# A masked-score product moved from TensorE to VectorE, with several steps reordered, in a two-layer hybrid decoder kernel

### Which function is being tuned?

```python
def forgetting_attention(q, k, v, f_logit):          # 16 heads of 64
    ...
    c = jnp.cumsum(jax.nn.log_sigmoid(f_logit.astype(f32)), axis=1).transpose(0, 2, 1)
    def block(j):                                    # 128 queries
        ...
        s = jnp.einsum('bhqd,bhkd->bhqk', qb, kh) + cb[..., :, None] - c[:, :, None, :]
        s = jnp.where(kpos[None, :] <= qpos[:, None], s, -jnp.inf)
        return jnp.einsum('bhqk,bhkd->bhqd', jax.nn.softmax(s, axis=-1), vh)
    ...

def token_mixer(xn, ...):
    lru_in, fox_qkv, fox_f, ml_qkv, ml_if, ml_o, gate_in = split_columns(xn @ w_in)
    ya = rg_lru(causal_depthwise_conv(lru_in, conv_w, conv_b), wa, ba, wx, bx, lam)
    ...
    yb = forgetting_attention(...)
    ...
    yc = mlstm_mixer(...)                            # 8 heads of 128
    g = jax.nn.sigmoid(gate_in + gate_b).reshape(B, S, N_BRANCHES, D_MODEL)
    merged = g[:, :, 0] * (ya @ w_br_lru) + g[:, :, 1] * (yb @ w_br_fox) + g[:, :, 2] * (yc @ w_br_mlstm)
    return merged @ w_out

def reference(x, ...):
    for l in range(DEPTH):                           # 2 layers
        xn = rms_norm(x, norm1_w[l])
        x = x + token_mixer(xn, ...)
        hn = rms_norm(x, norm2_w[l])
        x = x + peer_ffn(hn, ...)                    # product keys, 128 * 128 experts
    return rms_norm(x, final_norm_w)
```

### What was edited?

Six things are done, all in the token mixer but the last:

- In FQ the causal mask is no longer added by a product of the identity with the mask (and the two GpSimd copies that set up its operands go). VectorE adds it to the diagonal 128 x 128 block in PSUM, waits for itself, and then takes the negated maximum of the row.
- In FQ's order, each Y step follows its last V step at once, and the two score blocks of the next round stand ahead of the V steps. VectorE's low part of the round before moves from score 5 to score 2, and the low keys from scores 2 and 3 to 3 and 4.
- In MQ the second transpose of a table block moves ahead of the second decay mask, and the third ahead of the first weighing. For the last heads, the low parts of the earlier rounds stand between the steps of the normalisation, and TensorE takes the last two terms of two projections alternately.
- ScalarE evicts the first half of the values before the tanh and the exponential of the LRU's second half.
- The last two blocks turned ahead come before the first half of the output is taken, not behind it.
- In the expert phase VectorE turns chunks 24 and 25 within the loop.

```diff
--- before.py
+++ after.py
@@ -169,15 +169,12 @@
             seq.append(("T", k - 2))
         if k < 16:
             seq.append(("S", k))
-        if k == 17 and more:
-            seq.append(("S", 16))
-        if k == 11:
-            seq.append(("Y", 0))
+        if k > 16 and more:
+            seq.append(("S", k - 1))
         if k >= 3:
             seq.append(("V", k - 3))
-    if more:
-        seq.append(("S", 17))
-    seq.append(("Y", 1))
+            if (k - 3) % 8 == 7:
+                seq.append(("Y", (k - 3) // 8))
     return seq
 
 
@@ -465,7 +462,7 @@
         sq_ready = Count(sem("sq_ready"), dict(LRU=(2, 1)))
         lru_done = Count(sem("lru_done"), dict(LRU=(2, 1)), 1)
         merged_ready = Count(sem("merged_ready"), dict(MB=(4, 2), MC=(4, 2)), 1)
-        sel_ready = Count(sem("sel_ready"), dict(FZ=(1, 2), FQ=(4, 4), MQ=(4, 1)))
+        sel_ready = Count(sem("sel_ready"), dict(FQ=(4, 4), MQ=(4, 1)))
         fox_high = [Count(sem(f"fox_high{s}"), dict(FQ=(4, 2))) for s in range(4)]
         srow_ready = Count(sem("srow_ready"), dict(FQ=(4, 16)))
         rinv_ready = Count(sem("rinv_ready"), dict(FQ=(4, 16)))
@@ -494,7 +491,7 @@
         ch_ready = Count(sem("ch_ready"), vsplit)
         cl_ready = Count(sem("cl_ready"), vsplit)
         dve_step = Count(sem("dve_step"), dict(
-            P=(1, 17), GE=(1, 1), LRU=(1, 32), G=(1, 21), MB=(4, 1), MQ=(4, 8),
+            P=(1, 17), GE=(1, 1), LRU=(1, 32), G=(1, 21), FQ=(4, 16), MB=(4, 1), MQ=(4, 8),
             WQ=(3, 82)))
         last_key_step = Count(sem("last_key_step"), dict(REST=(1, 80)))
 
@@ -911,8 +908,6 @@
 
                 split_rounds(L, "FV")
                 split_rounds(L, "MA")
-                nc.gpsimd.tensor_copy(sel[:, 0, :], ident[:, :]).then_inc(sel_ready.sem, 1)
-                nc.gpsimd.tensor_copy(sel[:, 1, :], mask_q[:, :]).then_inc(sel_ready.sem, 1)
                 split_round(L, "FZ", 0, (0,))
                 pool.wait_ge(lru_done.sem, lru_done.at(L, "LRU", 1, 1))
                 stand(pool)
@@ -1172,10 +1167,9 @@
                         pe.wait_ge(sel_ready.sem, sel_ready.at(L, "FQ", i, 2 * pp + 2))
                     fill_wait(b, L, "FQ", i, u // 2)
                     for a in range(2):
-                        nc.tensor.matmul(bank[b][:, 0:(t + 1) * P], fox_q[pp][hp][:, a, t * P:(t + 1) * P],
-                                         fox_k[pp][hp][:, a, 0:(t + 1) * P], start=(a == 0), stop=False)
-                    nc.tensor.matmul(bank[b][:, t * P:(t + 1) * P], sel[:, 0, :], sel[:, 1, :], start=False, stop=True)\
-                        .then_inc(filled[b].sem, 1)
+                        mm = nc.tensor.matmul(bank[b][:, 0:(t + 1) * P], fox_q[pp][hp][:, a, t * P:(t + 1) * P],
+                                              fox_k[pp][hp][:, a, 0:(t + 1) * P], start=(a == 0), stop=(a == 1))
+                    mm.then_inc(filled[b].sem, 1)
 
                 for s in range(4):
                     if s == 3:
@@ -1321,9 +1315,11 @@
                         pe.wait_ge(split_ready.sem, split_ready.at(L, "MC", 1, s + 1))
                         pe.wait_ge(drained_sem[s], drnd(L, "MC", 1) + 1)
                         terms(s, range(KC - 2))
-                        pe.wait_ge(y_lo_ready.sem, y_lo_ready.at(L, "MQ", 3, 1))
+                    pe.wait_ge(y_lo_ready.sem, y_lo_ready.at(L, "MQ", 3, 1))
+                    for s in range(2):
                         terms(s, (KC - 2,))
-                        pe.wait_ge(y7_lo_ready.sem, y7_lo_ready.at(L, "MQ", 0, 1))
+                    pe.wait_ge(y7_lo_ready.sem, y7_lo_ready.at(L, "MQ", 0, 1))
+                    for s in range(2):
                         terms(s, (KC - 1,)).then_inc(proj_done, 1)
                     for s in range(2, 4):
                         project(L, "MC", 1, s, y_parts(y_hi))
@@ -1629,9 +1625,9 @@
                 act.wait_ge(xc_free.sem, xc_free.at(L, "LRU", 0, 1))
                 lru_gates(1, range(4))
                 lru_high(L, 0)
+                values(L, "FV", 0)
                 decay_tanh(1)
                 decay_exp(1)
-                values(L, "FV", 0)
                 decay_root(1)
                 values(L, "FV", 1)
                 gate(L, "MA", 0, 0, 0)
@@ -1706,7 +1702,7 @@
                                 act.wait_ge(ahead_done, AHEAD * L + AHEAD_IN["FQ"])
                             nc.scalar.copy(y_hi[:, ds(2 * i + u, 1), :], yT[:, ds(2 * i + u, 1), :])\
                                 .then_inc(y_hi_ready.sem, 1)
-                        if todo and (kind == "V" or (kind == "S" and u in (2, 17))):
+                        if todo and (kind == "V" or (kind == "S" and u == 2)):
                             fox_exp(*todo.pop(0))
                     assert not todo
                     stand(act)
@@ -2248,20 +2244,24 @@
                     fox_key_low(0, 1, hp)
 
                 def scores_and_roots(i, first=False, last=False):
+                    c = Chain(dve, dve_step, L, "FQ", i)
                     for u in range(17):
                         if u < 16:
                             b, n = 4 + u % 2, (u % 4 + 1) * P
                             dve.wait_ge(filled[b].sem, filled[b].at(L, "FQ", i, u // 2 + 1))
+                            diag = bank[b][:, n - P:n]
+                            c.step(V.tensor_tensor(diag, diag, mask_q[:, :], ALU.add))
+                            c.wait()
                             V.tensor_reduce(nmax[:, u:u + 1], bank[b][:, 0:n], AX.X, ALU.max, negate=True)\
                                 .then_inc(srow_ready.sem, 1)
                         if u >= 1:
                             b = 4 + (u - 1) % 2
                             dve.wait_ge(drained_sem[b], drained[b].at(L, "FQ", i, (u - 1) // 2 + 1))
                             V.reciprocal(rinv[:, u - 1:u], rsum[:, u - 1:u]).then_inc(rinv_ready.sem, 1)
-                        if u == 5 and not first:
+                        if u == 2 and not first:
                             low_part(L, "FQ", i - 1, y_lo, yT, y_hi, 2)
-                        if u in (2, 3):
-                            fox_key_low(i, 3, u - 2)
+                        if u in (3, 4):
+                            fox_key_low(i, 3, u - 3)
                         if u in (10, 11) and not last:
                             fox_query_low(i + 1, 0, u - 10)
                         if u in (12, 13) and not last:
@@ -2271,6 +2271,7 @@
                     if not last:
                         for hp in range(2):
                             fox_query_low(i + 1, 2, hp)
+                    c.close()
 
                 for hp in range(2):
                     fox_query_low(0, 2, hp)
@@ -2366,11 +2367,11 @@
                     turn_single(L, "MQ", i, 0)
                     decay_mask(i + 1, 0)
                     gated(i, 0)
+                    turn_single(L, "MQ", i, 1)
                     decay_mask(i + 1, 1)
                     gated(i, 1)
-                    turn_single(L, "MQ", i, 1)
+                    turn_single(L, "MQ", i, 2)
                     weigh(i + 1, 0)
-                    turn_single(L, "MQ", i, 2)
                     weigh(i + 1, 1)
                     turn_single(L, "MQ", i, 3)
                     c.close()
@@ -2378,12 +2379,12 @@
                 def last_heads(c):
 
                     normalise(c, 3, 0)
+                    low_part(L, "MQ", 0, y_lo, yT, y_hi, 1)
                     normalise(c, 3, 1)
+                    low_part(L, "MQ", 1, y_lo, yT, y_hi, 1)
                     gated(3, 0)
-                    low_part(L, "MQ", 0, y_lo, yT, y_hi, 1)
+                    low_part(L, "MQ", 2, y_lo, yT, y_hi, 1)
                     gated(3, 1)
-                    for i in (1, 2):
-                        low_part(L, "MQ", i, y_lo, yT, y_hi, 1)
                     c.close()
                     dve.wait_ge(y_hi_ready.sem, y_hi_ready.at(L, "MQ", 3, 1))
                     V.tensor_tensor(y_lo[:, 6, :], yT[:, 6, :], y_hi[:, 6, :].bitcast(F32), ALU.subtract)\
@@ -2423,7 +2424,7 @@
                 stand(dve)
                 with dve.Fori(2, 4) as i:
                     merge_turning(L, "MC", i, 4 * i + (AHEAD_AT["MC"] - 4))
-                for n in range(AHEAD - 4, AHEAD - 2):
+                for n in range(AHEAD - 4, AHEAD):
                     turn_ahead(L, n, n % 4)
 
                 def take_out(i, t):
@@ -2439,8 +2440,6 @@
 
                 for t in range(TT):
                     take_out(0, t)
-                for n in range(AHEAD - 2, AHEAD):
-                    turn_ahead(L, n, n % 4)
                 for t in range(TT):
                     dve.wait_ge(drained_sem[t], drnd(L, "OUT", 0) + 2)
                 take_out(1, 0)
@@ -2693,12 +2692,9 @@
                 choices = [second,
                            chain(best_keys(last_keys, LAST, 1, 2), choose(1, wts)),
                            chain(best_keys(last_keys, LAST, 2, 3), choose(2, wts))]
-                turn(4 * LEAD)
```

(4 more changed lines are left out.)

### Where does the old version spend its time?

How to read it: one execution, slowest core, us unless ns; L and a number is a source line. 1 busy time by engine, 2 the same in 40 slices (tenths; PEclk the granted TensorE clock), 3 DMA queues, 4 the chain that set the end, 5 groups by cost and what they waited for, 6 DMA issues and landing times.

```text
span 4293.8 us, 74157 instructions
## 1 busy us (share of the span) xinstructions
PE 4178.5 (97%) x21426; PEld 3646.2 (85%) x21426; DVE 2939.8 (68%) x5149; ACT 1753.8 (41%) x3256; POOL 2825.1 (66%) x1655
## 2 busy tenths in 40 slices
PE   8999999999999999999999999999999999999998
PEld 6788888889999997888877888887899999978787
DVE  6634445567788768888976444364677877688898
ACT  4155023124677653333341550232246776533333
POOL 6853875755577766666668548667656777666665
PEclk9999999999999999999999999999999999999999
DMA  3233955825699998999822339467257999989997
GB/s 107 88 118 109 279 162 171 241 82 163 249 341 356 323 300 291 347 349 350 291 84 93 115 107 295 153 179 221 83 168 267 349 350 320 296 321 345 337 348 276
DMA packets 494907, 1011.81 MB, mean 236 GB/s; under 512 B 51536, under 2 KB 320464, under 8 KB 491856
## 3 DMA queue, kind: packets, MB, share of 16 engines
q1 hardware_dynamic: 420656, 739.77, 53.4%
q0 software_dynamic: 73728, 268.47, 17.5%
q10 hardware_dynamic: 288, 1.05, 0.1%
HBM read 846.57 MB, written 162.53 MB: 235 GB/s over the span
## 4 chain that ended last, share of the span: by engine, by line
PE 83%; DMA 6%; issue 3%; DVE 2%; ACT 2%; SPq 2%; POOL 2%; DVEq 0%; ACTq 0%; POOLq 0%
PE bank L1367 13%; PE pair L1029 7%; PE bank L1371 6%; PE bank L1029 6%; PE sums L1424 5%; PE sums L1419 5%; PE sums L1429 5%; PE pair L1031 4%; PE sums L1398 3%; PE pair L1055 3%; PE bank L1031 3%; PE bank L1055 2%; PE bank L1419 2%; DMA ring<-u_tab 2%; PE bank L1429 2%
## 5 line engine op out<-in xcount | busy, mean ns | idle before, releaser
L866 POOL TENSOR_TENSOR w_hi<-ring,ones 128x1024 fp32r<-128x1024 f32 x272 | 542.2, 1994 | 536.4 <-PE bank L1055 158.5
L1367 PE MATMUL bank<-xT,w_hi 128*128 128x384 f32 x2048 | 709.0, 346 | 9.9 <-ACT qk L1851 4.8
L869 POOL TENSOR_TENSOR w_lo<-ring,w_hi 128x1024 fp32r<-128x1024 f32 x272 | 687.6, 2528 | 21.4
L1367 PE MATMUL bank<-xl_peer,w_hi 128*128 128x384 f32 x2048 | 688.7, 336 | 0.0
L853 POOL TENSOR_TENSOR w_lo<-ring,w_hi 128x1024 fp32r<-128x1024 f32 x192 | 462.9, 2411 | 305.7 <-ACT w_hi L1835 304.9
L860 POOL TENSOR_TENSOR cl<-att,ch 128x384 fp32r<-128x384 f32 x256 | 372.0, 1453 | 332.0 <-ACT ch L1910 331.1
L1841 ACT CAST w_hi<-ring 128x1024 fp32r<-128x1024 f32 x252 | 265.6, 1054 | 667.3 <-PE bank L1429 459.2
L2733 DVE TENSOR_TENSOR w_lo<-ring,w_hi 128x1024 fp32r<-128x1024 f32 x252 | 344.7, 1368 | 126.9 <-ACT w_hi L1841 125.4
L1367 PEld LDWEIGHTS bank<-xT,w_hi 128*128 128x128 f32 x2048 | 387.9, 189 | 11.5 <-ACT w_hi L1835 5.4
L1371 PE MATMUL bank<-xT,w_lo 128*128 128x384 f32 x2048 | 397.0, 334 | 0.0
L1367 PEld LDWEIGHTS bank<-xl_peer,w_hi 128*128 128x128 f32 x2048 | 387.8, 189 | 0.0
(11 more groups left out here) (421 smaller groups left out, 9856.4 us busy)
## 6 DMA issues: line engine op xcount, KB each, us to landing
ring<-v_tab SPq DMA_DIRECT2D x252, 512.0 KB, 6.5
ring<-w_stream SPq DMA_DIRECT2D x240, 512.0 KB, 3.7
g_spill<-gst SPq DMA_DIRECT2D x240, 192.0 KB, 4.4
vg<-w_spill SPq DMA_DIRECT2D x64, 704.0 KB, 10.3
att<-u_tab SPq DMA_DIRECT2D x320, 128.0 KB, 4.6
u_turned<-att SPq DMA_DIRECT2D x80, 512.0 KB, 5.8
ring<-u_tab SPq DMA_DIRECT2D x256, 128.0 KB, 4.1
ring<-u_turned SPq DMA_DIRECT2D x64, 512.0 KB, 5.6
```

Of the source, the lines that this page charges most:

```text
L866: nc.gpsimd.tensor_tensor(w_hi[b][:, 0:n], src, ones[:, 0:1].to_broadcast([P, n]), ALU.mult)\
L869: nc.gpsimd.tensor_tensor(w_lo[b][:, 0:n], src, w_hi[b][:, 0:n].bitcast(F32), ALU.subtract)\
L1367: nc.tensor.matmul(out, w_hi[s % 2][:, c * P:(c + 1) * P], dense_parts(c)[part], start=(c == 0 and part == 0), stop=False)
```

### What were the times without the change?

| | before |
|---|---|
| median of 3 runs | 4295.9 us (4295.52 to 4298.76) |
| profiled execution, its own time | 4295.52 us |
| its span, first to last instruction | 4293.8 us |
| granted TensorE clock, mean | 0.995 |
| TensorE products busy | 4178.5 us, 97% |
| VectorE busy | 2939.8 us, 68% |
| GpSimd busy | 2825.1 us, 66% |
| ScalarE busy | 1753.8 us, 41% |
| TensorE waits on the 512-column copy of step Y (L1702) | 5.4 us, 8 times |

### Did it help?

New time over old: 1.0082, so slower.

| | before | after |
|---|---|---|
| median of 6 runs each, beside one another | 4300.02 us (4295.52 to 4313.08) | 4337.77 us (4329.23 to 4346.8) |
| ratio, with its 95% interval | | 1.0082 (1.0062 to 1.0102) |
| profiled execution, its own time | 4295.52 us | 4341.13 us |
| its span | 4293.8 us | 4339.4 us |
| granted TensorE clock, mean | 0.995 | 0.990 |

The account below looks back on a forecast made before the run. TensorE, 97% busy, was taken to bound the kernel: 4296 - 9 (attention) + 20 (mLSTM rounds) + 2 (last heads) = 4309 us, taken down to 4307 as some reloads may land earlier; range 4286 to 4322.

Parts of the forecast that it names:

- stalls of TensorE in the mLSTM rounds: mLSTM rounds: moved transposes wait for the one staging buffer's store and reload, stalling TensorE 10 us a layer, 20 in all.
- the one for the last heads, the merge and the output: Behind the mLSTM rounds: 2 us added by a low part ahead of the second normalisation; output blocks' order falls into idle time.
- The net gain of 9 us that was forecast for the attention: Forgetting-attention rounds: mask products gone and copy waits mostly removed, less 6 us for VectorE's mask add; net 9 us gained.
- The third round of layer 1: mLSTM rounds: a stall of about 5 us in this round, against 2.6 us in each of the two before it.
- The bound for the third transpose, 709.9 us: mLSTM round: the third transpose, now ahead of the first weighing, can't start before about 709.9, where the weighing started at 706.26.
- the 128 products: Attention rounds, both layers: the mask products removed from TensorE, 0.06 to 0.11 us each, 8 to 14 us gained in all.
- the copies: Attention rounds: the earlier Y step takes away most of the 5.4 us products waited on ScalarE's 512-column copy.
- the longer chain: Attention rounds: VectorE adds the mask before each maximum, exponential some 0.4 us later; 6 us given back.
- What fell into idle time: Values, output blocks and expert turns: their new order falls into idle time, with no term in the sum.

### Why was the prediction wrong: right about the stalls in the mLSTM rounds, blind to the merge and the clock?

**The direction and the first cause were right, the size was a third.** The forecast was 4307 us, 11 us slower, by stalls of TensorE in the mLSTM rounds. Measured were 35 us (ratio 1.0082, 1.0062 to 1.0102). The step that failed is the one for the last heads, the merge and the output: 2 us in the sum, 24.6 us in the traces. The net gain of 9 us that was forecast for the attention did not appear either.

**The main cause is the new order of the work from the mLSTM rounds to the output, not the mask.** With that order put back in four places (the transposes in the mLSTM rounds, the last heads, the merge terms, the two blocks turned ahead of the output) and all else of the change kept, the kernel took 4290.75 us, a ratio of 0.9987 (0.9975 to 0.9999) to the kernel before. In the traces the mLSTM rounds cost 8.9 and 6.9 us in the two layers, and the stretch from there to the second norm 12.3 us in each, 40.4 us in all. TensorE was idle for 28.4 us more in these stretches than before, and the granted clock was short by 11.9 us (1 less the clock, times the length) where it had been short by nothing. That makes up the 40.4 us as a whole; taken singly the rounds lost 2.9 us more than this sum gives, the stretch behind them 2.8 us less.

**The mLSTM rounds.** The forecast was 20 us, from block transposes that share one staging buffer and so can't follow one another faster than their store and reload, with the weighing and then the scores queued behind. The first three transposes of a round start 6.9 to 8.5 us apart, the weighing starts right behind the third, and TensorE's scores wait 11.2 us in all. The two layers lost 15.8 us there; with the two transposes put back, the scores took 106.2 us from first to last, as before. This step was right in mechanism. Its size was too high, 20 us against stalls of 11.2 us and a loss of 15.8. The third round of layer 1 was forecast at 5 us and stalled 1.8: it was priced by a gap of 9.3 us between two transposes that was 7.7 us after the change. The bound for the third transpose, 709.9 us, was read from a row that names the weighing as what released it, with 0.22 us of waiting, and not a reload; it came out close by luck, as the reloads brought the third 6.9 to 7.1 us behind the second and that row stands 7.4 us behind. The half clock adds little here: 1.7 us in layer 1 and nothing in layer 2.

**The merge terms were not priced.** TensorE takes the last terms of two projections alternately, so the first of them ends only 0.7 us ahead of the second. GpSimd splits the next chunk into the buffer that the first one reads, and begins only then; TensorE waits 4.2 us a layer. The prediction passed over this edit: it looked at which inputs come late and not at who waits for the first output. With the terms put back in their old order the wait was gone and the stretch to the second norm was 9.8 us shorter over both layers.

**The last heads were sized at 2 us and cost more than five times that.** A low part is a subtraction of 128 x 1024 elements on VectorE. The low part ahead of the second normalisation was seen. Not seen was the second one, put between that normalisation and the first gating, which frees the bank that the second head's transposes need; and the 2 us over both layers leave 1 us for each layer, where the two low parts took 2.4 and 2.7 us, beside GpSimd's passes. TensorE waited 3.8 us a layer instead of 1.2, and with VectorE's old order there the stretch was 11.2 us shorter over both layers. In the kernel before, the two engines show the same thing from the other side:

```profile
...
726.69 1.21 DVE L2050 TENSOR_TENSOR y_lo<-big,y_hi 128x1024 fp32r<-128x1024 f32 x1
...
726.75 2.90 POOL L866 TENSOR_TENSOR w_hi<-ring,ones 128x1024 fp32r<-128x1024 f32 x1 [4.89 <-PE bank L1055]
...
728.42 5.65 DVE L2050 TENSOR_TENSOR y_lo<-big,y_hi 128x1024 fp32r<-128x1024 f32 x2
...
```

The low part takes 1.21 us here, and GpSimd's pass beside it 2.90 us where most of its kind take 1.9. The next two low parts, which start at 728.42 beside that pass and the one behind it, take 5.65 us together, so that the trace before showed the higher price too. The Trainium skill, GPSIMD Engine Reference, section Specifications, says that GpSimd's SBUF interfaces are shared with VectorE, with contention for VectorE instructions that have two SBUF inputs. The low part has two such inputs and the trace agrees, with 1.21 us against 2.4 to 2.8 for the same instruction after the change, and up to 3.4 before it.

**The clock was left out.** The prediction counted a stall at its own length. Behind a stall of 2.25 us in the mLSTM rounds, and behind those of 3.81 and 4.20 us, the granted clock fell to 0.50, 1.2 GHz, and products that had been 0.23 us apart went 0.43 us apart. The mean granted clock over the span was 0.990 after and 0.995 before; 0.005 of 4339 us is about 22 us at most, of the 45.6 us between the two spans. That is at most about half of the loss, and the forecast had none of it; 11.9 us of it lie in the mLSTM rounds and the stretch behind them, and most of the rest ahead of the mLSTM in layer 2. Not every stall is followed by it: in the mLSTM rounds of layer 2 six stalls of up to 1.9 us, 5.5 us in all, left the granted clock at 1.00. In the traces this part did not come back piece by piece. Over the rounds and the stretch behind them in both layers, the clock was short by 11.9 us in the changed kernel, by 13.6 us with the rounds' order put back alone, by 11.9 with the last heads' and by 8.5 with the merge terms', and by nothing with all of them back; these stretches were 10.5, 7.8 and 12.0 us shorter, 30.3 together, against 39.0 with all. These are single executions. The times can't show it: with one order undone the ratios were 1.0066, 1.0068 and 1.0076, with intervals of 0.002 to 0.003 to either side. The Trainium skill, TensorE: Matmul & The Clock Gate, section What's actually happening, says that the gate lets half of the pulses through or all of them depending on how busy the array has been recently. By that rule a stall can cost more than its length, and the trace agrees: 0.57 in the four microseconds behind the 2.25 us stall.

**The attention rounds gave less than summed.** The forecast was 8 to 14 us for the 128 products, some 4 us for the copies, 6 us given back to the longer chain, 9 us net. In the changed kernel's trace the stretches from a layer's first transposes to its first mLSTM score, which hold the attention, were 3.5 us longer over both layers, with the clock short by 6.8 us more than before; with the orders behind the attention put back they were 0.4 us longer than before. The products held: with the mask left out altogether the kernel took 0.9968 (0.9957 to 0.9980) of the time before, 13.7 us or 0.11 us for each product, and in the traces the stretches with the attention were 8.9 us shorter. With the mask moved and no order changed it took 0.9991 (0.9981 to 1.0001), 3.9 us less, so that VectorE's add and wait give back 9.8 us at the middle, but roughly 3 to 16 by the intervals, from which the forecast 6 is not told apart. By the traces it is 7.3 us in the stretches with the attention, beside 5.0 us of longer waits on ScalarE and 3.4 us of lower clock. The step for the copies failed: the 5.4 us of waits for the 512-column copy did vanish, but the same step now waits for the value that ScalarE still has to scale, 9.1 us, as it stands right behind the product that makes it. A second wait of 5.1 us is new too, of a projection on VectorE's low keys, which stand one score later. No run had this order alone. But the kernel with the mask moved, the new attention order and the other small edits together (0.9987, 0.9975 to 0.9999) is not told from the one with the mask moved alone, and TensorE waited 20.4 us in its attention rounds against 19.3: the new order gave nothing that shows.

**What fell into idle time.** Of the two blocks turned ahead of the output, the prediction said that they are worth nothing; TensorE's wait there rose from 1.7 to 4.3 us over both layers, and was 1.7 us again with them and the three other orders put back. That was not timed alone. The values and the expert turns were not tried alone either; with both kept, the kernel was not slower than before.

### What carries over to other kernels?

In a kernel with a full TensorE, read each reordering twice: which input comes later for the engine that was moved, and who waits for the output that now comes later. A transfer through a single buffer has a rhythm of its own, here 7 to 9 us, and work that stands behind it on an in-order engine inherits the wait. Price a stall of TensorE with the half clock that may follow it. Undo related edits together as well as singly: each one undone alone moved the ratio by 0.06 to 0.16% here, which its interval does not tell from nothing, and all four by 0.95%.

### What did the runs show of the hardware that was not expected?

- The granted clock fell to 1.2 GHz behind a stall of 2.25 us on a TensorE whose products had followed one another 0.23 us apart until then. It stayed at 1.00 through the stalls of layer 2's mLSTM rounds, the longest 1.9 us.
- One VectorE subtraction of 128 x 1024 elements from SBUF took 1.21 us, and up to 3.4 us beside GpSimd's passes.
- A 128-column product with its own weights, whose record lasts 0.22 us and whose successor starts 0.06 us later, was worth 0.11 us (0.07 to 0.14 by the interval of the time, 0.07 in the trace).
